# Sample GLA states as the stationary operand, with four query columns streamed

### What is the reference?

```python
b = jnp.cumsum(g, axis=3)
q_dec = q * jnp.exp(b)
k_dec = k * jnp.exp(-b)
scores = jnp.where(causal, jnp.einsum('bhnid,bhnjd->bhnij', q_dec, k_dec), 0.0)
o_intra = jnp.einsum('bhnij,bhnjv->bhniv', scores, v)
kv = jnp.einsum('bhncd,bhncv->nbhdv', k * jnp.exp(b_last - b), v)
...
    return dec[..., None] * s + kv_n, s          # new state, state before
...
o_inter = jnp.einsum('bhncd,nbhdv->bhncv', q_dec, s_prev)
o = (o_intra + o_inter)
...
o = o * lax.rsqrt(jnp.mean(jnp.square(o), axis=-1, keepdims=True) + RMS_EPS) * norm_g
o = o.reshape(bsz, t, GLA_DV) * jax.nn.silu(r)
```

### What does the change do?

The stationary and the moving operand of the query product change places: the state (128 x 128 halves) is stationary and the four query columns of its sequence stream, so that the result comes out feature-major in bank 7. The intra product follows, the masked queries `qm` with their memset, the copy `os_`, the eight transposes and the load of `idf` are gone, the intra product moves from g = 17 to g = 18, and x tile 3 is loaded without the wait for the copy.

```diff
-            if g == 17:
+            if g == 18:
                 pe.wait_ge(*s_sT.got("s"))
                 pe.wait_ge(*s_vA.got(SMP))
                 pe.wait_ge(*s_vD.got(SMP))
-                for hb in range(2):
-                    claim(6 + hb)
-                    for h in (2 * hb, 2 * hb + 1):
-                        pe.matmul(pb[6 + hb][0:NS, (h % 2) * 256:(h % 2 + 1) * 256], lhsT=sTs[:, h, :],
-                                  rhs=vs[:, h * 256:(h + 1) * 256], start=(h % 2 == 0), stop=False, skip_group_check=True)
+                claim(7)
+                for f in range(NCH):
+                    pe.matmul(pb[7][:, f * NS:(f + 1) * NS], lhsT=vs[:, f * 128:(f + 1) * 128], rhs=sTs[:, f // 2, :],
+                              start=(f == 0), stop=False, skip_group_check=True)
             for s in seq_at.get(g, ()):
                 sb = s0buf(s)
                 pe.wait_ge(*s_S0[sb].got(s))
-                for h in range(4):
-                    ins = pe.matmul(pb[6 + h // 2][0:NS, (h % 2) * 256:(h % 2 + 1) * 256], lhsT=qm[:, s, h, :], rhs=S0[sb][:, h, :],
-                                    start=False, stop=(s == NSEQ - 1 and h % 2 == 1), skip_group_check=True)
+                for f in range(NCH):
+                    ins = pe.matmul(pb[7][:, f * NS + 4 * s:f * NS + 4 * s + 4], lhsT=S0[sb][:, f // 2, (f % 2) * 128:(f % 2 + 1) * 128],
+                                    rhs=qsf[:, f // 2, 4 * s:4 * s + 4], start=False, stop=(s == NSEQ - 1 and f == NCH - 1),
+                                    skip_group_check=True)
                 ins.then_inc(*s_qsp.tick(s))
...
-        pe.wait_ge(*s_osb.got(1))
-        held[6] = held[7] = s_osb.got(1)
-        for c in range(NCH):
-            ins = pe.transpose(out=pb[7][:, c * NS:(c + 1) * NS], in_=os_[:, c * 128:(c + 1) * 128], identity=idf[:])
-        ins.then_inc(*s_otp.tick())
         held[7] = s_on.got(SMP)
...
-        act.wait_ge(*s_otp.got())
+        act.wait_ge(*s_qsp.got(NSEQ - 1))
...
-        dve.wait_ge(*s_qmz.got())
-        for h in range(4):
-            ins = dve.scalar_tensor_tensor(out=qm_diag(h), in0=pb[b][:, h * NS:(h + 1) * NS].rearrange("p (s r) -> p s r", r=4),
-                                           scalar=QSCALE, in1=eb[0][:, h * NS:(h + 1) * NS].rearrange("p (s r) -> p s r", r=4),
-                                           op0=ALU.mult, op1=ALU.mult)
-        ins.then_inc(*s_qk.tick(SMP))
+        dve.wait_ge(*s_op.got(11, 1))
+        dve.scalar_tensor_tensor(out=qsf[:, :, :], in0=qps, scalar=QSCALE, in1=ebs, op0=ALU.mult, op1=ALU.mult).then_inc(*s_qk.tick(SMP))
...
-        dve.wait_ge(*s_qsp.got(NSEQ - 1))
-        for hb in range(2):
-            dve.tensor_copy(out=os_[:, hb * 512:(hb + 1) * 512], in_=pb[6 + hb][0:NS, :]).then_inc(*s_osb.tick(hb))
...
-        pool.wait_ge(*s_qkp.got(SMP))
-        pool.memset(qm[:], 0.0).then_inc(*s_qmz.tick())
...
-        sp.dma_start(out=idf[:], in_=cst_d[0:64, C_ID:C_ID + 64]).then_inc(*s_cst.tick(by=16))
...
-        sp.wait_ge(*s_osb.got(1))
         load_x(3)
```

More of the change, by code:

```diff
@@ L177, in emit @@
     caus = at("caus", (128, 128), F32, HH + 32768)
-    idf = at("idf", (64, 64), F32, HH + 33280)
     csm = at("csm", (64, 64), F32, HH + 33536)
@@ L184, in emit @@
     eke = at("eke", (128, 4, NS), F32, XF + 20480 + 2048)
-    qm = at("qm", (128, NSEQ, 4, NS), F32, RING + 16384)
-    os_ = at("os_", (64, 1024), F32, RING + 16384)
+    qsf = at("qsf", (128, 4, NS), F32, XF + 54784)
     osqs = at("osqs", (128, 2, 4, NS), BF16, RING + 16384 + 4096)
@@ L192, in emit @@
     xbid = at("xbid", (128, 128), F32, XF + 45056)
-    def qm_diag(h):
-        a = qm[:, :, h, 0:4]
-        return bass.AP(a.tensor, a.offset, [list(a.ap[0]), [4 * NS + 4, NSEQ], [1, 4]])
     s0buf = lambda s: s if s < 12 else s - 8
@@ L240, in emit @@
     s_rp, s_si, s_og = sig("s_rp"), sig("s_si"), sig("s_og")
-    s_cum, s_els, s_eke, s_qmz, s_kkm = sig("s_cum"), sig("s_els"), sig("s_eke"), sig("s_qmz"), sig("s_kkm")
+    s_cum, s_els, s_eke, s_kkm = sig("s_cum"), sig("s_els"), sig("s_eke"), sig("s_kkm")
     s_S0 = [sig("s_S0_%d" % i) for i in range(12)]
     s_gsd = [sig("s_gsd%d" % i) for i in range(12)]
-    s_qsp, s_ksp, s_Sn, s_osb, s_otp = sig("s_qsp"), sig("s_ksp"), sig("s_Sn"), sig("s_osb"), sig("s_otp")
+    s_qsp, s_ksp, s_Sn = sig("s_qsp"), sig("s_ksp"), sig("s_Sn")
     s_lp = sig("s_lp")
@@ L904, in dve_program @@
         dve.tensor_tensor(out=kks[:, :, :], in0=kps, in1=eke[:, :, :], op=ALU.mult)
-        dve.wait_ge(*s_qmz.got())
-        for h in range(4):
-            ins = dve.scalar_tensor_tensor(out=qm_diag(h), in0=pb[b][:, h * NS:(h + 1) * NS].rearrange("p (s r) -> p s r", r=4),
-                                           scalar=QSCALE, in1=eb[0][:, h * NS:(h + 1) * NS].rearrange("p (s r) -> p s r", r=4),
-                                           op0=ALU.mult, op1=ALU.mult)
-        ins.then_inc(*s_qk.tick(SMP))
+        dve.wait_ge(*s_op.got(11, 1))
+        dve.scalar_tensor_tensor(out=qsf[:, :, :], in0=qps, scalar=QSCALE, in1=ebs, op0=ALU.mult, op1=ALU.mult).then_inc(*s_qk.tick(SMP))
         dve.wait_ge(*s_vp.got(SMP, 0))
-        dve.wait_ge(*s_op.got(11, 1))
         dve.tensor_copy(out=vs[:, 0:512], in_=pb[b0][0:NS, :]).then_inc(*s_vD.tick(SMP))
@@ L948, in dve_program @@
                 dve.wait_ge(*s_rsd.got("s"))
-                dve.wait_ge(*s_osb.got(1))
                 dve.tensor_tensor(out=hq[SMP].rearrange("p (h v) n -> p h v n", h=4),
```

### What does the profiler show before the change?

One profiled execution on the slowest core, in us unless ns is written; L12 is line 12 of the kernel. 1 busy time (PEld: TensorE's weight loads), 2 busy tenths in 40 slices (PEclk: granted clock), 3 DMA queues, 4 the chain that ended last, 5 costly groups with the idle time before them and its releaser, 6 DMA issues.

```text
span 1647.9 us, 25878 instructions; the slowest of 8 cores (1639.5 to 1647.9 us)
## 1 busy us (share of the span) xinstructions
PE 1553.1 (94%) x8718; PEld 732.8 (44%) x8718; DVE 872.1 (53%) x1358; ACT 572.4 (35%) x940; POOL 259.9 (16%) x266
## 2 busy tenths in 40 slices
PE   5999988899999999999999899999999999999993
PEld 1444544444444444444444345444444444444441
DVE  2556555558744443434368755668644443443377
ACT  2465682146510301302356322256401302202365
POOL 2100101322000000000264000175000000000362
PEclk9999999999999999999999999999999999999997
DMA  9323017995331133033113000091133033000013
GB/s 144 54 75 52 13 40 187 210 249 90 52 52 27 26 52 52 1 51 52 24 29 52 1 1 8 5 150 23 30 52 52 1 52 52 1 1 1 1 78 135
DMA packets 48673, 91.75 MB, mean 56 GB/s; under 512 B 2960, under 2 KB 22544, under 8 KB 46496
## 3 DMA queue, kind: packets, MB, share of 16 engines
q0 software_dynamic: 27760, 54.69, 20.9%
q1 hardware_dynamic: 20784, 35.40, 7.0%
HBM read 127.07 MB, written 17.70 MB: 88 GB/s over the span
## 4 chain that ended last, share of the span: by engine, by line
PE 77%; DVE 8%; issue 5%; DMA 5%; ACT 3%; POOL 1%; DVEq 1%; SPq 1%; ACTq 0%; POOLq 0%
PE pb L513 62%; DMA gs<-S 4%; PE pb L367 3%; DVE xf L990 3%; PE pb L357 2%; PE pb L518 2%; DVE xf L1000 2%; PE pb L428 2%; PE pb L564 1%; PE pb L566 1%; DMA scf<-cst 1%; PE pb L377 1%; PE pb L284 1%; ACT rst L717 0%; PE pb L470 0%
## 5 line engine op out<-in xcount | busy, mean ns | idle before, releaser
L513 PE MATMUL pb<-xb,ring 128*128 128x512 bf16 x2816 | 611.7, 379 | 4.3 <-DVE hq L1064 4.3
L513 PE MATMUL pb<-hq,ring 128*128 128x512 bf16 x2560 | 574.9, 380 | 0.0
L513 PEld LDWEIGHTS pb<-xb,ring 128*128 128x128 bf16 x2816 | 274.0, 98 | 336.4 <-issue 9.9
L513 PEld LDWEIGHTS pb<-hq,ring 128*128 128x128 bf16 x2560 | 250.1, 98 | 299.4 <-issue 1.8
L747 ACT ACTIVATE sqt<-pb 128x512 f32<-128x512 f32 x264 | 156.9, 595 | 606.4 <-PE pb L513 593.1
L1017 DVE SCALAR_TENSOR_TENSOR hq<-pb,sqt 128x512 bf16<-128x512 f32 x264 | 182.1, 691 | 254.0 <-ACT sqt L747 254.0
L1031 DVE TENSOR_TENSOR xf<-xf,pb 128x512 f32<-128x512 f32 x198 | 136.0, 687 | 169.0 <-PE pb L513 161.7
L1158 POOL TENSOR_SCALAR xb<-xf,prx 128x512 bf16<-128x512 f32 x96 | 152.0, 1585 | 299.6 <-DVE xf L1031 276.5
L1035 DVE SCALAR_TENSOR_TENSOR xf<-xf,prx,pb 128x512 f32<-128x512 f32 x96 | 71.7, 747 | 75.4 <-PE pb L513 75.2
L763 ACT ACTIVATE zsq<-xf,prx 128x512 bf16<-128x512 f32 x96 | 69.2, 721 | 91.5 <-DVE xf L1031 60.6
L1000 DVE TENSOR_TENSOR xf<-xf,rst 128x512 f32<-128x512 f32 x128 | 96.3, 753 | 0.0
(11 more groups left out here) (173 smaller groups left out, 1105.1 us busy)
## 6 DMA issues: line engine op xcount, KB each, us to landing
ring<-mlp_w_up POOLq DMA_DIRECT2D x8, 2048.0 KB, 17.2
ring<-mlp_w_down POOLq DMA_DIRECT2D x8, 2048.0 KB, 15.9
S<-sg SPq DMA_DIRECT2D x16, 512.0 KB, 7.4
xf<-xt SPq DMA_DIRECT2D x4, 2048.0 KB, 16.6
gs<-S SPq DMA_DIRECT2D x16, 512.0 KB, 12.0
yt<-xf SPq DMA_DIRECT2D x8, 1024.0 KB, 3.9
ring<-conv_w_in POOLq DMA_DIRECT2D x3, 2048.0 KB, 15.9
xb<-xt POOLq DMA_DIRECT2D x4, 1024.0 KB, 11.9
```

The lines of the kernel that those rows point to most:

```text
L513: ins = pe.matmul(pb[b][:, :], lhsT=wts(name)[:, c, m * 128:(m + 1) * 128], rhs=src[:, c, :], start=(c == 0), stop=(c == NCH - 1))
```

### What were the times without the change?

| what | us |
|---|---|
| time, median of 3 | 1647.61 (1645.75 to 1837.58) |
| the profiled execution's own time | 1648.96 |
| its span, slowest core | 1647.9 |
| spans of the 8 cores | 1639.5 to 1647.9 |
| TensorE busy | 1553.1 (94%) |
| VectorE busy | 872.1 (53%) |
| ScalarE busy | 572.4 (35%) |
| GpSimd busy | 259.9 (16%) |
| chain of waits that ended last, TensorE's share | 77% |
| the same, DMA's share | 5% |
| state stores (`gs<-S`) on that chain | 4% |

### What was predicted before the run?

In the sample stage TensorE is full, but state transfers set the pace late. Of 12 us saved on the engine most is lost; about 2 us of earlier transfers gives 1645 us, about 2.5 below 1647.6, range 1639 to 1653.

### Faster or slower?

The kernel needs nearly the same time, 0.23% more.

| | before | after |
|---|---|---|
| time, median of 11 | 1646.02 (lowest 1643.92) | 1651.64 (lowest 1646.32) |
| ratio of after to before | | 1.0023, 95% interval 1.0013 to 1.0032 |
| the profiled execution's own time, and its span | 1648.96, 1647.9 | 1652.54, 1651.5 |
| first query product, median of 8 cores | 260.95 | 255.3 |
| first `wo` matmul, median of 8 cores (latest) | 328.3 (331.4) | 327.7 (336.4) |

The change made the kernel 0.23% slower, about 4 us; the forecast was 2.5 us faster. The comparisons leave disturbed executions out, but those of the runs with 64 columns, with spread steps and with the intra product put back still hold one or two each at 1666 to 1673 us, in which some cores end some 25 us late at a lower mean clock (in the one that was profiled, 0.81 of full from 379 to 539 us, behind this stage), so their intervals are wide.

A forecast was written before the change was run, and what follows sets the result against it.

The forecast's parts named there:

- the strongest way to slower: Sample steps: 136 ns passes or dearer (+5 us), 1.2 GHz through fourteen mixed groups (+24 us), 1676 us; slower 0.03.
- dearer passes: Query product: passes at 136 ns or above, 2.18 us for sixteen, 5 us more over the steps.
- the sum that gave 1645 us: Sample stage: of 12 us off TensorE most is lost before the end; about 2 us earlier transfers, about 2.5 below 1647.6.
- The price of a pass: Query product: 0.085 us a pass, 1.36 us for 16, 0.5 us less a step, 8 us over sixteen steps.
- The other bound that was weighed: Query product: recorded weight load of 136 ns a pass, 2.18 us for 16, 5 us more; not taken.
- the sixteen that the prediction names: Old query product: sixteen passes over 256 streamed columns, to be swapped for f32 weight loads with four columns each.
- The start of the stage: Before the intra matmuls: 3.92 us wait shrinks by about 1.8 us; 3.5 us memset costs the engine about 1 us.
- the transfers take back what the engine gains: Late sample stage: state transfers and stores set the pace, so most of 12 us is lost; about 2 us kept.

The follow-up runs named there:

- spread steps: The changed kernel with sample steps 9 to 15 each moved one projection group later: 1665.75 us median of nine, ratio 1.0047 (1.0003 to 1.0091).

### Why was the prediction wrong?

**The main cause of the slowdown is TensorE's clock.** With the state as stationary operand the engine runs at 1.2 GHz for longer stretches of the sample steps, and so does all that lies in them: a projection group takes 3.39 us in place of 1.74. Each core spent 17.2 to 37.8 us of the stage at the lower clock, against 3.5 to 7.0 us before. Two cores of one execution show the price: core 2 had 20.6 us more of it than core 0, reached the output projection 9.85 us later and ended 11.3 us later.

The clock falls twice. The fall in the middle comes where two sample steps follow each other. With all steps parted by projection groups, and nothing else of the products changed, the middle was clear on seven of eight cores and the kernel went from 1.0023 to 1.0003 of the time before (the two intervals, 1.0013 to 1.0032 and 0.9992 to 1.0014, just touch). That run also put the intra product, which the change had moved, back to its old place; with this alone the kernel took 1650.1 us and both falls stayed. With the same loads but 64 streamed columns for four, the fall there was gone on all eight cores (two fell later, about waits of 2.48 and 1.97 us for a state). The fall at the start comes in or just behind a wait of TensorE for VectorE, before the change as well; but then the clock was back after 3.5 to 7.0 us, and with the new product after 10 to 17. Neither parted steps nor 64 columns shortened that (10 to 17 us in both), so what keeps the clock down there stays open. So does why one core recovers from the fall in the middle after about 3 us and another after about 20 in the same program.

**The step that failed** is the place of the clock in the sum. The prediction named the fall to 1.2 GHz as the strongest way to slower, but as all or nothing: on top of dearer passes and through all fourteen groups that hold sample steps, 1676 us, with a chance of 0.03 for slower by over 2%. In the sum that gave 1645 us the clock had no term, so a partial fall that eats the small gain was not in it. The runs showed 10 to 34 us more at half clock on a core than before, of which half is lost: an estimate of 5 to 17 us. The range, up to 1653 us, held the time because it was wide, not because the mechanism was right; the forecast lay on the wrong side, 2.5 us faster for 4 us slower. A row that warned of it was at hand: before the change too the clock fell at the start of this stage (0.87 of full from 257 to 270 us on core 4), and a projection group took 3.17 us there against 1.90 us later (start, us, work):

```profile
257.81 3.17 PE L428 MATMUL pb<-xb,ring 128*128 128x512 bf16 x8
...
265.83 1.90 PE L428 MATMUL pb<-xb,ring 128*128 128x512 bf16 x8
```

**The price of a pass**, a weight load with its streamed columns, was too low at 0.085 us. The estimate came from eight f32 transposes, which have loads of the same type and 128 columns, but of 64 partitions in place of 128, and 64 streamed columns; why they are quicker no run shows. 16 passes took 1.77 us at the full clock, 0.111 each, so the swap saves 0.10 us a step and 1.6 us in all, not 8. The other bound that was weighed, 0.136 us from the recorded weight load, was too high by as much. The old product had eight passes over 256 columns in a step, not the sixteen that the prediction names; its sum does not use that number.

**The start of the stage** was under-sized the other way. About 2.8 us were expected from the memset that is gone and from the projection group that now runs ahead of the engine's wait; the first query product came 5.6 us earlier (median of cores, 260.95 to 255.3). The group ran before the wait at the full clock, in place of 3.1 us at the lower clock after it. The longer stage ate it: 67.3 us from the first query product to the output projection before, 72.4 after.

**That the transfers take back what the engine gains** held for the slowest core, and in part. With seven eighths of the query products left out, 25 us of TensorE's work, the kernel still took 0.9981 of the time before (0.9952 to 1.0010). Its slowest core stood 11.80 us behind keys that GpSimd made late because it waited for state stores, and 4.54 us for a state (3.66 before). But two cores of that execution ended 18 and 19 us earlier than before the change, and all had 23.5 to 33.9 us at half clock, so not all that was lost there is the transfers'. With the steps parted, the slowest core reached the output projection 7 us earlier than the slowest one before and then waited 4.41 us for a cast behind such stores. So with a full clock in the middle of the stage the change had little to win; no run kept the clock up through the whole stage. The state that came 3.66 us late, which the prediction calls 14, is that of the fourteenth step, 13 in the kernel's count; no number hangs on it.

### What carries over to other kernels?

Swapping the operands of a small product trades streamed columns for weight loads; price a pass from one with the same type, columns and partitions, since the loads then set the time (0.111 us a pass with 4 columns, 0.114 with 64) and the same type and columns alone were not enough here (0.085 us for the transposes). Read the granted clock of every stretch next to its busy share, on all cores: an engine that is busy all the time can be at half speed, and the slowest of eight cores pays for the worst draw. Before shortening a stage that shares its time with transfers, leave the work out once and see how much of the end moves, core by core.

### What did the runs show of the hardware?

The pitch of f32 loads of 128 columns and 128 partitions was 111 ns at the full clock and 209 ns at half (3.35 us for 16), and 64 streamed columns in place of 4 added 4 ns a pass. In the kernel before, 64 bf16 loads of 128 columns with 64 streamed columns each took 1.88 us, 29 ns a pass. The Trainium skill (TensorE: Matmul & The Clock Gate, "LDWEIGHTS (loading the stationary operand)") gives the columns divided by 1.2, an estimate of 107 ns for 128 columns; the f32 rows at the full clock agree, those at half clock do not, nor do the eight f32 transposes of 64 partitions (85 ns). The same page of the Trainium skill, "Weight-path perf modes — Fast Weight Load (FWL) and DoubleRow", excepts f32 from the quicker load, and the 29 against 111 ns agree.

Sixteen cores were profiled with a pair of query products in a row in the middle of the stage (after the change, and with only the intra product put back). On fifteen the clock fell at the second of the two; on the last, core 7 after the change, it fell in the projection group before them, behind a wait of 0.49 us, and was still down at the pair. With the steps parted there, it fell at that place on none of sixteen. How long it stayed down differed from core to core, 3.2 to 20.8 us.
